# Statistics on ScalarE, packed low-rank products and modulated rows on VectorE in a two-layer decoder step on Trainium2

**Profile.** One profiled execution on the slowest core, in us unless ns is written; L12 is line 12 of the kernel. 1 busy time (PEld: TensorE's weight loads), 2 busy tenths in 40 slices (PEclk: granted clock), 3 DMA queues, 4 the chain that ended last, 5 costly groups with the idle time before them and its releaser, 6 DMA issues. The chain is left out here.

```text
span 4032.4 us, 71373 instructions
## 1 busy us (share of the span) xinstructions
PE 3333.9 (83%) x27000; PEld 1934.7 (48%) x27001; DVE 1586.6 (39%) x3166; ACT 1017.3 (25%) x1600; POOL 644.6 (16%) x502
## 2 busy tenths in 40 slices
PE   5599996799897593899997499996995875999864
PEld 1266653688887352333332246665984441333321
DVE  0210010576777585222222732002764853222226
ACT  0100021322321220344332100113662212433322
POOL 0000001332323023000000100000861321000001
PEclk8799987899998796999998789998997977999987
DMA  9754422112111636799996632216745446999995
GB/s 397 272 214 171 169 91 90 66 41 70 49 41 42 223 123 253 269 360 398 399 397 262 259 84 73 73 68 119 189 144 171 143 179 237 390 399 398 396 349 205
DMA packets 366497, 833.86 MB, mean 207 GB/s; under 512 B 35614, under 2 KB 123952, under 8 KB 360521
## 3 DMA queue, kind: packets, MB, share of 16 engines
q1 hardware_dynamic: 276876, 485.28, 35.4%
q0 software_dynamic: 61968, 244.44, 15.5%
q10 hardware_dynamic: 27408, 100.66, 6.4%
HBM read 667.97 MB, written 166.56 MB: 207 GB/s over the span
## 5 line engine op out<-in xcount | busy, mean ns | idle before, releaser
L2090 PE MATMUL moe_ps_h<-experts_w_in,moe_xT 128*64 x1472 | 656.2, 603 | 74.1 <-DVE moe_lane L2234 51.6
L2093 PE MATMUL moe_ps_h<-moe_lane,moe_xT 128*64 128x512 f32 x1472 | 656.4, 603 | 0.0
L2090 PEld LDWEIGHTS moe_ps_h<-experts_w_in,moe_xT 128*64 128x64 f32 x1472 | 199.4, 139 | 488.0 <-issue 488.0
L2090 PE MATMUL moe_ps_y<-experts_w_out,moe_hT 128*64 x768 | 344.3, 602 | 18.7 <-ACT moe_lane L2168 18.7
L2093 PE MATMUL moe_ps_y<-moe_lane,moe_hT 128*64 128x512 f32 x768 | 344.3, 602 | 0.0
L2168 ACT ACTIVATE moe_lane<-experts_w_in 128x1024 f32 x190 | 200.0, 1055 | 562.4 <-SPq L2005 222.2
L2688 PE MATMUL qkv_ps<-qkv_hh,projections_wr 128*128 128x352 f32 (+1 forms) x1152 | 336.4, 454 | 2.6 <-DVE projections_x L2621 2.6
L451 PE MATMUL mix_ps<-first_mix,first_wr 128*128 128x344 f32 x1152 | 333.4, 452 | 0.9 <-ACT mix_hT L487 0.9
L2234 DVE COPY moe_lane<-experts_w_in 128x1024 f32 x190 | 130.4, 696 | 441.9 <-SPq L2005 200.6
L2688 PEld LDWEIGHTS qkv_ps<-qkv_hh,projections_wr 128*128 128x128 f32 x1152 | 219.1, 191 | 116.5 <-DVE projections_x L2621 2.8
L451 PEld LDWEIGHTS mix_ps<-first_mix,first_wr 128*128 128x128 f32 x1152 | 218.8, 190 | 115.1 <-ACT mix_hT L487 1.1
(11 more groups left out here) (414 smaller groups left out, 5466.2 us busy)
## 6 DMA issues: line engine op xcount, KB each, us to landing
experts_w_in<-in_moe_w_in_dram SPq DMA_DIRECT2D x116, 2048.0 KB, 22.4
experts_w_out<-in_moe_w_out_dram POOLq DMA_DIRECT2D x58, 2048.0 KB, 13.9
ada_w<-in_ada_w_dram SPq DMA_DIRECT2D x32, 1536.0 KB, 21.6
moe_X<-t_xs_d ACTq DMA_DIRECT2D x52, 512.0 KB
t_proj_d<-mix_ev POOLq DMA_DIRECT2D x48, 516.0 KB
experts_w_in<-in_moe_w_in_dram ACTq DMA_DIRECT2D x6, 4096.0 KB, 13.7
t_ysl_d<-moe_y ACTq DMA_DIRECT2D x48, 512.0 KB, 7.3
wkv_raw<-t_proj_d SPq DMA_DIRECT2D x40, 516.0 KB
```

Of the source, the lines that this page charges most:

```text
L2090: ins = pe.matmul(out[column(0), half], lhsT[:, k, column(0)], rhs, start=start and i == 0, stop=stop and i == 1)
L2093: ins = pe.matmul(out[column(1), half], lhsT[:, k, column(1)], lane[:, q % LANE, i], start=start and i == 0, stop=stop and i == 1)
```

**Timings so far.**

| | us |
|---|---|
| median of 3 runs | 4030.71 |
| range of the runs | 4024.27 to 4031.95 |
| the profiled execution, its own time | 4034.16 |
| span of the profiled execution | 4032.4 |
| PE busy | 3333.9 (83%) |
| DVE busy | 1586.6 (39%) |
| ACT busy | 1017.3 (25%) |
| POOL busy | 644.6 (16%) |

**Computes.**

```python
def layer_norm(x, g, b):
    mu = x.mean(-1, keepdims=True)
    var = jnp.square(x - mu).mean(-1, keepdims=True)
    return (x - mu) * lax.rsqrt(var + LN_EPS) * g + b

def rwkv7_time_mix(h, ...):                      # layer 0
    xx = h_prev - h
    xr, xw, xk, xv, xa, xg = [h + xx * mu[i] for i in range(6)]
    r, k, v = xr @ w_rkv[0], xk @ w_rkv[1], xv @ w_rkv[2]
    w_log = -softplus(-(w0 + tanh(xw @ w1) @ w2)) - 0.5      # w1 [1024, 64]
    a_lr = sigmoid(a0 + (xa @ a1) @ a2)                       # a1 [1024, 64]
    g = sigmoid(xg @ g1) @ g2                                 # g1 [1024, 160]
    ...                                          # recurrence, group norm, gate, @ w_o

def trunk(x, c, ...):
    for layer in range(2):
        sh, sc, gt = ada_mod(c, ...)
        hm = x * (1 + sc) + sh
        mix = rwkv7_time_mix(hm, ...) if layer == 0 else dilated_attention(...) @ w_o_attn
        x = layer_norm(ALPHA * x + gt * mix, ln_g[layer, 0], ln_b[layer, 0])
        sh2, sc2, gt2 = ada_mod(c, ...)
        ff = moe_ffn(x * (1 + sc2) + sh2, ...)   # router, top-2 of 32 experts
        x = layer_norm(ALPHA * x + gt2 * ff, ln_g[layer, 1], ln_b[layer, 1])
```

**Patch.** Three parts of the program change.

1. **Low-rank stage.** W and A are computed together. Their first products share the array: W in its columns 0 to 63, A in 64 to 127 (L499 of the changed file), each from its own mixed input. Their second products share it by rows: `hid` holds W's 64 rows above and A's 64 below, and `w2` likewise. ScalarE evacuates the slices of W, VectorE those of A, each with two `ev` buffers of its own. The 32 last columns of G's first product are computed as four column groups of 32, each over a quarter of the channels, and summed by a product with a `fold` matrix of four stacked identities. In G's second product the 32-row part of each of the three slices uses a row group of its own. The second-product weights are all loaded once, ahead. The mixed input of G is made by VectorE between the evacuations. `ada` now lies in `ev`, `part` and `hid2` in `xx`.
2. **Post stages.** The mean and the variance are no longer computed by VectorE's `bn_stats`: ScalarE sums `t1` with an accumulator (`sum`), scales it to -mean (`nme`), sums the squares about the mean (`sq`) and takes the root (`sd`). VectorE's `xg` = (t1 - mean) * gain and `x1` = xg * rs + bias take the place of four operations, and VectorE makes `xs` and `xm`, which GpSimd did. In layer 1 `mix(t + 3)` is cut in two, the part up to `c0` before `gmul(t)` and the rest after `res(t)`; `weights(t + 3)` now comes first in a tile on ScalarE. In layer 0 `group_scale` is cut in two likewise.
3. **Combine stages.** The same statistics on ScalarE; VectorE keeps five operations of a tile and the tiles overlap over two rounds.

TensorE around the low-rank stage, before. `first_mix` is the mixed input, `first_wr` the weights of r, k and v, `mix_w` the tile `w1` or `w2`.

The diff, cut to its core. The low-rank stage on VectorE, TensorE and ScalarE:

```diff
+                dve.wait_ge(s_f, 1)
+                ready = 0
+                for n in range(NSL):
+                    o, x = divmod(n, 3)
+                    if n in (0, 12, 23):
+                        mixed(5, 5, ready)
+                        ready += 1
+                    if x == 0 and o >= 2:
+                        dve.wait_ge(s_evf[2 + o % 2], 16 * (o // 2))
+                    dve.wait_ge(s_wa, n + 1)
+                    dve.tensor_copy(ev[:, 2 + o % 2, x * SL:(x + 1) * SL], bank[2 * (n % 4) + 1][:, 0:SL]).then_inc(s_ae, 1)
...
+                for k in range(KC):
+                    pe.wait_ge(s_mx, KC * 4 + k + 1)
+                    for b3 in range(3):
+                        for a in range(2):
+                            ins = pe.matmul(bank[b3][64 * a:64 * a + 64, 0:SL], w1[:, k, 64 * a:64 * a + 64], sl(mix[:, 1 - a, k, :], b3),
+                                            start=(k == 0), stop=(k == KC - 1))
+                ins.then_inc(s_f, 1)
...
+                for n in range(NSL):
+                    o, b3 = divmod(n, 3)
+                    if n >= 4:
+                        pe.wait_ge(s_we, n - 3)
+                        pe.wait_ge(s_ae, n - 3)
+                    for a in range(2):
+                        h = slice(64 * a, 64 * a + 64)
+                        ins = pe.matmul(bank[2 * (n % 4) + a][:, 0:SL], w2[h, o * P:(o + 1) * P], sl(hid[h, :], b3), start=True, stop=True)
+                    ins.then_inc(s_wa, 1)
...
+                    for b3 in range(3):
+                        pe.matmul(bank[b3][:, 0:SL], w1[:, k, 0:P], sl(mix[:, 1, k, :], b3), start=(k == 0), stop=(k == KC - 1))
+                    if k % 4 == 3:
+                        for b3 in range(3):
+                            for a in range(4):
+                                kk = k - 3 + a
+                                ins = pe.matmul(bank[3 + b3][32 * a:32 * a + 32, 0:SL], w1[:, kk, P:160], sl(mix[:, 1, kk, :], b3),
+                                                start=(k == 3), stop=(k == KC - 1))
+                ins.then_inc(s_f, 1)
...
+                for n in range(NSL):
+                    o, x = divmod(n, 3)
+                    if x == 0:
+                        act.wait_ge(s_evf[o % 2], 16 * (NRKV // 2 + o // 2))
+                    act.wait_ge(s_wa, n + 1)
+                    act.activation(ev[:, o % 2, x * SL:(x + 1) * SL], bank[2 * (n % 4)][:, 0:SL], ACT.Copy).then_inc(s_we, 1)
```

The post stage, on GpSimd, ScalarE and VectorE:

```diff
-                    dv_.wait(pool, f"x1{t}")
-                    o = xm[:, t]
-                    po_.step(f"xs{t}", pool.tensor_tensor(o, x1[:, t % 2], mod[:, kind, 2], ALU.mult))
-                    po_.wait(pool, f"xs{t}")
-                    po_.step(f"xm{t}", pool.tensor_tensor(o, o, mod[:, kind, 1], ALU.add))
...
+                    if combined(t + AHEAD):
+                        weights(t + AHEAD)
+                    if normed(t + AHEAD):
+                        squares(t + AHEAD)
...
-                        squares(t + AHEAD)
-                    dv_.wait(act, f"eps{t}")
-                    ac_.step(f"sd{t}", act.activation(rs[:], rs[:], ACT.Sqrt))
+                        deviation(t + AHEAD)
+                    dv_.wait(act, f"res{t}")
+                    ac_.step(f"sum{t}", act.activation(x[:, t % 2], t1[:], ACT.Identity, accum_out=total))
+                    ac_.wait(act, f"sum{t}")
+                    ac_.step(f"nme{t}", act.activation(nmean, total, ACT.Copy, scale=-1.0 / D))
+                    ac_.wait(act, f"nme{t}")
+                    ac_.step(f"sq{t}", act.activation(x[:, t % 2], t1[:], ACT.Square, bias=nmean, accum_out=spread))
+                    ac_.wait(act, f"sq{t}")
+                    ac_.step(f"sd{t}", act.activation(rs, spread, ACT.Sqrt, bias=eps[:], scale=1.0 / D))
...
+                    if combined(t + AHEAD):
+                        mix(t + AHEAD, parts=(0,))
...
                     dve.wait_ge(s_x[j], 16 * (t // 2 + 1))
-                    op("res", dve.scalar_tensor_tensor(out=t1[:], in0=x[:, j], scalar=ALPHA, in1=t1[:], op0=ALU.mult, op1=ALU.add))
-                    op("st0", dve.bn_stats(st[:, 0], t1[:, 0:512]), False)
-                    op("st1", dve.bn_stats(st[:, 1], t1[:, 512:D]))
-                    op("ag", dve.bn_aggr(mv[:], st[:]))
-                    op("eps", dve.tensor_scalar(rs[:], mv[:, 1:2], LN_EPS, None, ALU.add), False)
-                    ac_.wait(dve, f"sd{t}")
-                    op("rs", dve.reciprocal(rs[:], rs[:]))
-                    op("xn", dve.tensor_scalar(t1[:], t1[:], mv[:, 0:1], rs[:], ALU.subtract, ALU.mult))
-                    if t >= 2:
...
-                    op("xg", dve.tensor_tensor(x1[:, j], t1[:], ln[:, 0], ALU.mult))
-                    op("x1", dve.tensor_tensor(x1[:, j], x1[:, j], ln[:, 1], ALU.add), False)
+                    op("res", dve.scalar_tensor_tensor(out=t1[:], in0=x[:, j], scalar=ALPHA, in1=t1[:], op0=ALU.mult, op1=ALU.add), False)
                     if combined(t + AHEAD):
-                        mix(t + AHEAD)
+                        mix(t + AHEAD, parts=(1,))
...
+                    ac_.wait(dve, f"sd{t}")
+                    op("rs", dve.reciprocal(rs, rs), False)
...
+                    op("xg", dve.scalar_tensor_tensor(out=x1[:, j], in0=t1[:], scalar=nmean, in1=ln[:, 0], op0=ALU.add, op1=ALU.mult))
+                    op("x1", dve.scalar_tensor_tensor(out=x1[:, j], in0=x1[:, j], scalar=rs, in1=ln[:, 1], op0=ALU.mult, op1=ALU.add))
+                    op("xs", dve.tensor_tensor(xm[:, t], x1[:, j], mod[:, kind, 2], ALU.mult))
+                    op("xm", dve.tensor_tensor(xm[:, t], xm[:, t], mod[:, kind, 1], ALU.add), False)
```

The combine stage, on ScalarE and VectorE:

```diff
-                    dv_.wait(act, f"eps{t}")
-                    ac_.step(f"sd{t}", act.activation(rs[:, t:t + 1], rs[:, t:t + 1], ACT.Sqrt))
-                    dv_.wait(act, f"nm{t}")
-                    ac_.step(f"xn{t}", act.activation(x[:, t], x[:, t], ACT.Identity, scale=rs[:, t:t + 1], bias=nm[:, t:t + 1]))
+                    c = slice(t, t + 1)
+                    dv_.wait(act, f"res{t}")
+                    ac_.step(f"sum{t}", act.activation(Y[:, t, 1], x[:, t], ACT.Identity, accum_out=total[:, c]))
+                    ac_.wait(act, f"sum{t}")
+                    ac_.step(f"nme{t}", act.activation(nmean[:, c], total[:, c], ACT.Copy, scale=-1.0 / D))
+                    ac_.wait(act, f"nme{t}")
+                    ac_.step(f"sq{t}", act.activation(Y[:, t, 1], x[:, t], ACT.Square, bias=nmean[:, c], accum_out=spread[:, c]))
+                    ac_.wait(act, f"sq{t}")
+                    ac_.step(f"sd{t}", act.activation(rs[:, c], spread[:, c], ACT.Sqrt, bias=eps[:], scale=1.0 / D))
...
-                    dv_.step(f"rs{t}", dve.reciprocal(rs[:, t:t + 1], rs[:, t:t + 1]))
-                    dv_.wait(dve, f"rs{t}")
-                    dv_.step(f"nm{t}", dve.tensor_scalar(nm[:, t:t + 1], mv[:, t, 0:1], rs[:, t:t + 1], -1.0, ALU.mult, ALU.mult))
-                def gain(t):
-                    ac_.wait(dve, f"xn{t}")
+                    dv_.step(f"rs{t}", dve.reciprocal(rs[:, c], rs[:, c]))
...
-                    dv_.step(f"xg{t}", dve.tensor_tensor(x[:, t], x[:, t], ln[:, 0], ALU.mult))
+                    dv_.step(f"xg{t}", dve.scalar_tensor_tensor(out=x[:, t], in0=x[:, t], scalar=nmean[:, c], in1=ln[:, 0], op0=ALU.add, op1=ALU.mult))
                     dv_.wait(dve, f"xg{t}")
-                    dv_.step(f"xb{t}", dve.tensor_tensor(x[:, t], x[:, t], ln[:, 1], ALU.add))
-                for t in range(TT + 2):
+                    dv_.step(f"xb{t}", dve.scalar_tensor_tensor(out=x[:, t], in0=x[:, t], scalar=rs[:, c], in1=ln[:, 1], op0=ALU.mult, op1=ALU.add))
```

259 lines of the change are left out of this document (152 added, 107 removed).

**Forecast.** TensorE was taken to bound the low-rank stage and layer 0's post stage, VectorE the combine stages and layer 1's early tiles. Terms -60 - 15 - 13 + 1.5 + 4 = -82.5 us gave 3948 us, range 3930 to 3976.

**Effect.** The kernel now needs 1.5% less time.

The changed kernel took 3963.68 us (median, 3960.0 to 3972.78) against 4027.49 us (4023.63 to 4031.95): ratio 0.9845, 95% interval 0.9822 to 0.9867, a gain of 64 us. A later comparison gave 0.9848 (0.9827 to 0.9870).

A forecast was written before the change was run, and what follows sets the result against it.

The forecast's parts named there:

- the tails: End of each post stage: last tile's statistics and modulation passes delay the selection chain, +2 us in each layer.
- Combine stages: Both combine stages: a VectorE tile falls from 6.86 to 5.0 us, gaining 15 us in layer 1, 13 in layer 0.
- Packing: Low-rank stage: packed products share a slot, 113 slots replacing 192 products; skill's speedups: 3.07 row tiles, 2.38 column tiles.
- W and A second: Low-rank stage, second products of W and A: eight output pairs at 3.1 us, 25 us; bounds 15 and 35.
- The rival that stores bind: Low-rank stage: stores bind both packed products, 2.2 us a store and 3.2 a G output, 3963 us; chance 0.20.
- The bound of 35 us for the whole term's gain: Low-rank stage: smallest gain expected, with W and A second and G second both at their upper ends.
- The low-rank term: Low-rank stage: 86.3 us instead of 146.6, a gain of 60 us, bounds 35 and 72.
- Layer 1's post stage: Layer 1's tiles: longer early turns against later tiles winning back 1 to 2 us, +1.5 us; bounds -8 and +12.
- The loop that the forecast built: Layer 1's post stage: new chain from xm through transposes, router, exponential, gmul, res and root, about 21 us a turn.
- `gmul` beside GpSimd: Layer 1's post stage: gmul reads PSUM, so Pool should not slow it; if it did, a turn is 1.1 us longer.
- Layer 0: Layer 0's post stage: VectorE stays below TensorE's 18.6 us a tile, so TensorE remains the bound, gain 0.
- VectorE as the bound: Layer 1's post stage before the change: VectorE binds tiles 0 to 4 at about 20.5 us; TensorE needs 18.6.

The follow-up runs named there:

- both loops open: Changed kernel with layer 1's attention-group loads issued earlier and ScalarE's exponential moved between its copies of z and xmT: 3948.6 us, ratio 0.9811.
- two edits: Each alone in the changed kernel's layer 1 post stage: exponential moved earlier on ScalarE, 3980.82 us; attention-group loads issued earlier, 3957.46 us.

**Why the prediction was right, and where it was off.**

Of the missing 16 us, 8.5 are in the profile, which shortened by 74.0 us and not by 82.5: 5.7 in layer 1's post stage, 2.7 in the low-rank stage, 1.6 in the two combine stages, and 1.5 the other way elsewhere. The other 7 are in the step from profile to median: the forecast put the median 3.5 us below the profiled execution, and it came 3.6 above (3963.68 against 3960.04). The parts were mostly right; two errors in the post stages, 7 us too little in layer 1's tiles and 2 to 3 too much in the tails, cancelled in part, which is luck.

- **Combine stages, right.** A tile was put at 5.0 us and took 4.97; the gains were put at 13 and 15 us and were 12.1 and 14.3 in the profile. (The forecast's own ends, 2303.4 and 2291, give 12.4 and not 13.)
- **Packing, right.** Column halves and row halves shared a slot (96 records in the time of 48 for the columns; for the rows, with three buffers, 12 records, three slots, in 1.93 us). Counted from start to start, four groups of 32 columns did the work of 12 products in 1.88 us, 3.7 of 4; three row groups that of three in 0.78 us, 2.3 of 3. The Trainium skill ("TensorE: Matmul & The Clock Gate", Measured speedup vs the span model) has 3.07 for four row tiles and 2.38 for three column tiles. The trace agrees for the rows, where the forecast's reading of it, 1.3 slots, is the 0.78 us; the four column groups here, 3.7 of 4, did better per tile than its three.
- **W and A second, right in size, the reason wrong in part.** The forecast had 25 us, from "the two stores of the A part did not slow each other". It took 26.8, or 25.4 in the profile without the start at half the clock. But the DMA engines were full for part of it, at 387 GB/s, so that two streams leave none of their rate over, which "did not slow each other" takes for granted. The rival that stores bind was weighed with a share of 0.53, which belongs to one store stream beside products at half the clock; beside the same products at full clock one stream has 0.61 and 0.65 (545 to 550 us, the kernels with only the combine or only the post stages changed). Halving the bytes gains 4.1 us and a third buffer 4.0; how the rest divides into rate and latency is not measured. The bound of 35 us for the whole term's gain is also a slip: both upper ends, 35 and 30.9 us, make it 40.
- **The low-rank term, mis-sized.** "A gain of 60 us" was 57.3 between the two profiles. But 11 us of that are the episode at half clock in W's second product, which the forecast had seen and counted as part of the kernel. Against the two profiles without it the gain is 46 to 48 us, and timed alone the part gave 43 (32 to 56). The forecast noted that the median lay 3.5 us below the profiled execution; the medians of later comparisons lay 7 to 13 below it. With 47 us for this term the parts in the profile come to 62, and 64 (54 to 72) were timed, which speaks for most timed executions being without the episode. That is an argument: no run shows in how many of them it occurs.
- **Layer 1's post stage, the step that failed.** "I put this at +1.5 us", with +2 for the tail, was +9.2: 6 us more. The loop that the forecast built, 21 us over the exponential, exists: 21.2 in the third turn, where both waits stand side by side, and 21.1 to 22.3 where the loads are early. What was missed is the load. `mix(t + 3)` stood at the end of a tile, some 20 us after its loads were issued (3140.06 to 3159.85 for tile 4). The first half now stands ahead of `gmul(t)`: for tile 4 the loads are issued at 3073.55, VectorE is ready for them 6 us later and gets them at 3089.07. The queue's order was not changed, and ahead of these loads stands one of x, which waits for `sq(t - 2)` where it waited for `res(t - 2)` before. The forecast counted what stood behind the moved step, not what it needs. It also had "the first tile about 1 more", which was 4.5 and 2.1 in the two profiles. The later tiles won back 4.9 us where it had 1 to 2.
- **`gmul` beside GpSimd, right.** The five `gmul` that started within a GpSimd pass (2.85 to 2.88 us) took 1.22 us as the others did; `res` behind them, with two SBUF inputs, took up to 1.67 instead of 1.22.
- **Layer 0, right; the tails, too high.** Layer 0's middle lost nothing (154.1 us from first to last `gmul` in both profiles). Each tail was put at +2. Layer 0's first selection is 2.0 us later behind the last `gmul`, as forecast, but the last selection, which the rest of the chain follows, is later by 0.2 to 0.3 us in both layers.
- **VectorE as the bound, half right.** Before, VectorE's turn of 20.57 us was longer than the 18.60 that TensorE takes in its quickest tiles. But 2.50 us of that turn is VectorE's wait for the exponential (3205.79, L1615), and TensorE's next tile took 22.3 us (3187.97 to 3210.28), with 9.32 us for a half of its products instead of 7.03. So VectorE's work alone was not shown to be the bound. After the change its work does not bind either: with both loops open TensorE does.

**What to carry to other kernels.**

When a step is moved forward, its inputs have to be moved with it: look up which wait, on which queue, releases each load that it reads, and how long before the new place that is. On an in-order engine a step should not be taken ahead of one that others wait for until its own input is surely there; two edits of which one loses 17 us and the other gains next to nothing can gain 15 us together. A term of the sum that comes from a stretch at half clock should be priced at full clock too, since another execution may not have it.

**What the runs showed of the hardware.**

A stretch of 24 products at K = 64 took 25.7 and 25.5 us, most of it at a granted clock of 0.50, in two profiles of one program, and 15.5 us (540.07 to 555.61) in a profile of a program with the same code in that place. Four groups of 32 columns did nearly the work of four products in the time of one (12 in 1.88 us). Stores of 516 KB, two at a time, kept the DMA engines at 387 to 390 GB/s, at which a pair of them (1.03 MB) is 2.7 us. The stores of A were issued 3.1 us apart on average with two buffers each (548.72 to 570.56, seven steps) and 2.6 us apart with three (546.82 to 564.98). A VectorE pass that reads PSUM took 1.22 us beside a GpSimd pass, one with two SBUF inputs up to 1.67.
